# Gate products spread between the level products of a chunked recurrence

**Profiler page.** How to read it: one execution, slowest core, us unless ns; L and a number is a source line. 1 busy time by engine, 2 the same in 40 slices (tenths; PEclk the granted TensorE clock), 3 DMA queues, 4 the chain that set the end, 5 groups by cost and what they waited for, 6 DMA issues and landing times.

```text
span 1731.8 us, 26337 instructions
## 1 busy us (share of the span) xinstructions
PE 1562.4 (90%) x10902; PEld 1085.2 (63%) x10902; DVE 813.4 (47%) x1679; ACT 384.3 (22%) x954; POOL 2.2 (0%) x6
## 2 busy tenths in 40 slices
PE   9999999999999999999999999999999666666566
PEld 5877888884487787888647878999853111112111
DVE  5666567665576664765646468564431000000001
ACT  4263131110225522311102571112111000000001
POOL 0000000000000000000000000000000000000000
PEclk9999999999999999999999999999999878878876
DMA  9324335344442252553543322121999999999997
GB/s 392 136 74 155 137 122 212 148 192 170 190 187 98 84 184 74 189 193 146 194 175 146 122 108 89 52 76 51 375 377 370 427 425 423 424 425 425 425 421 311
DMA packets 50050, 386.37 MB, mean 223 GB/s; under 512 B 5648, under 2 KB 6160, under 8 KB 10384
## 3 DMA queue, kind: packets, MB, share of 16 engines
q1 hardware_dynamic: 47952, 375.16, 54.5%
q10 hardware_dynamic: 1984, 9.57, 1.4%
HBM read 383.65 MB, written 1.05 MB: 222 GB/s over the span
## 4 chain that ended last, share of the span: by engine, by line
PE 74%; DMA 20%; DVE 2%; ACT 2%; SPq 1%; issue 1%; DVEq 0%; ACTq 0%
PE ps L239 54%; DMA arena<-in_stream 12%; DMA par<-in_stream 4%; PE ps L2380 3%; PE ps L1129 2%; DMA ring<-in_stream 2%; PE ps L1617 2%; DMA const<-in_stream 2%; PE ps L243 1%; PE ps L1257 1%; PE ps L1217 1%; PE ps L776 1%; PE ps L1274 1%; SPq L3783 1%; PE ps L1718 0%
## 5 line engine op out<-in xcount | busy, mean ns | idle before, releaser
L239 PE MATMUL ps<-arena 128*128 128x256 f32 (+4 forms) x2364 | 527.0, 484 | 77.7 <-DMA arena<-in_stream 68.9
L239 PEld LDWEIGHTS ps<-arena 128*128 128x128 f32 (+1 forms) x2364 | 309.5, 172 | 256.9 <-issue 121.2
L239 PE MATMUL ps<-ring,arena 128*128 128x256 f32 (+5 forms) x1172 | 329.9, 524 | 39.4 <-DMA ring<-in_stream 34.2
L239 PEld LDWEIGHTS ps<-ring,arena 128*128 128x128 f32 (+1 forms) x1172 | 179.9, 177 | 160.8 <-issue 80.4
L239 PE MATMUL ps<-arena,ring 128*128 128x256 f32 (+1 forms) x1140 | 233.4, 352 | 0.4 <-DVE small L1146 0.3
L239 PEld LDWEIGHTS ps<-arena,ring 128*128 128x128 f32 x1140 | 190.5, 191 | 29.8 <-issue 10.4
L3062 DVE TENSOR_TENSOR arena<-arena,ps 128x512 f32<-128x512 f32 x8 | 5.5, 688 | 302.4 <-PE ps L2840 302.4
L2840 PE MATMUL ps<-arena 128*32 128x512 f32 x218 | 134.3, 746 | 0.0
L239 PE MATMUL ps<-arena,spare 128*128 128x128 f32 x510 | 65.5, 278 | 0.0
L1164 ACT ACTIVATE arena<-arena,small 128x256 f32<-128x256 f32 x112 | 55.7, 498 | 44.1 <-DVE small L1146 44.0
L239 PEld LDWEIGHTS ps<-arena,spare 128*128 128x128 f32 x510 | 60.4, 192 | 0.7
(11 more groups left out here) (473 smaller groups left out, 1979.4 us busy)
## 6 DMA issues: line engine op xcount, KB each, us to landing
ring<-in_stream SPq DMA_DIRECT2D x131, 1024.0 KB, 4.9
arena<-in_stream SPq DMA_DIRECT2D x111, 1024.0 KB, 15.9
arena<-in_stream SPq DMA_DIRECT2D x24, 2048.0 KB, 36.3
ring<-in_stream SPq DMA_DIRECT2D x12, 2048.0 KB, 31.4
spare<-in_stream SPq DMA_DIRECT2D x5, 2048.0 KB, 39.4
par<-in_stream SPq DMA_DIRECT2D x8, 1024.0 KB, 38.8
const<-in_stream SPq DMA_DIRECT2D x8, 1024.0 KB, 38.7
spare<-in_stream SPq DMA_DIRECT2D x6, 1024.0 KB, 8.9
```

The costliest lines, as they stand in the source:

```text
L239: ins = self.pe.e.matmul(out, lhsT, rhs, start=start, stop=stop)
```

**Timings so far.**

| what | value |
|---|---|
| median of three runs | 1734.81 us |
| profiled execution, its own time | 1733.58 us |
| its span | 1731.8 us |
| TensorE busy | 1562.4 us (90%) |
| VectorE busy | 813.4 us (47%) |
| ScalarE busy | 384.3 us (22%) |
| chain that ended last | PE 74%, DMA 20% |
| levels 1 to 5 of both halves (first to last start of a level product) | 1067.6 to 1187.9 us |
| DMA in the last twelve of 40 slices | 370 to 427 GB/s, the very last 311 |
| granted TensorE clock in the recurrence | 1.00 |

**Task.**

```python
def step(state, inp):
    r_t, w_t, k_t, v_t, kk_t, a_t = inp
    sa = jnp.einsum('dbhij,dbhj->dbhi', state, -kk_t)
    state = (state * w_t[..., None, :] + sa[..., :, None] * (kk_t * a_t)[..., None, :]
             + v_t[..., :, None] * k_t[..., None, :])
    return state, jnp.einsum('dbhij,dbhj->dbhi', state, r_t)
...
_, ys = lax.scan(step, state0, inputs)      # 2 directions x 8 heads, 256 tokens, 64x64 states
...
gates = jax.nn.sigmoid(p_gate).reshape(B, S, N_BRANCH, D)
merged = (gates[:, :, 0] * (y_a @ w_branch_rwkv[l]) + gates[:, :, 1] * (y_b @ w_branch_pool[l])
          + gates[:, :, 2] * (y_c @ w_branch_attn[l]))
```

**Modification.** The 14 gate products ahead of levels 1 to 5 become six ahead of the level and two at each of four places inside it: behind each of the two P groups, and, for each direction, between the two later groups (in level 5, ahead of the only one). The number of gate products and their order among themselves stay.

```diff
-FILL_PRODUCTS, FILL_FIRST, FILL_LEVEL, FILL_STATE = 7, 10, 14, 7
+FILL_PRODUCTS, FILL_FIRST, FILL_LEVEL, FILL_BETWEEN, FILL_STATE = 7, 10, 6, 2, 7
...
                 else:
                     level_product(p, pe, p.act_tiles, n, e, p.Pb[e], p.X[e])
                     p.mark[f"P{e}"] = p.act_tiles.opened
+                    gate_fill_pe(p, pe, w, FILL_BETWEEN)
             for e in range(2 if n else 0):
                 pe.e.wait_ge(p.act_tiles.drained, p.mark[f"P{e}"])
 
 
                 if n < 5:
                     level_product(p, pe, p.dve_tiles, n, e, p.XT[e], p.Pb[e])
+                gate_fill_pe(p, pe, w, FILL_BETWEEN)
                 level_product(p, pe, p.dve_tiles, n, 1 - e, p.Pb[e], p.XT[e])
```

**Forecast.** The prediction took TensorE as the bound in the levels; 38 trips at 0.17 us (6.5 us) and 0.6 us of mask waits made about 7 us slower, forecast 1741 us, range 1735.5 to 1746.

**Effect.** Change in run time: +0.59%.

The kernel after took 1742.62 us (median of 6 runs, 1741.68 to 1744.48) beside 1732.16 us for the kernel before (6 runs, 1730.74 to 1735.43). The ratio is 1.0059, 95% interval 1.0048 to 1.0070: 10.2 us slower (8.3 to 12.1). The profiled execution took 1741.68 us.

What follows compares the result with a forecast made beforehand.

Steps and rivals of the forecast that it cites:

- The bound: In the levels TensorE is busy for all of 12.00 us, leaving no idle time for gate products to fill.
- The count of trips: Extra trips from level products to gate products and back: four in levels 1 to 4, three in level 5, 38 in all.
- The price of a trip: TensorE going from level products to gate products and back: estimated 0.17 us a trip, bounds 0.08 to 0.25.
- breaks inside the fill: Breaks within the gate products before a level, counted together with one trip in the 0.28 us left of 9.04 us.
- The wait at level 1: With six products ahead instead of fourteen, the second group asks for its mask about 0.3 us early, twice: 0.6 us.
- The way to the other side: In the levels, gate weight loads hide under level products, trips cost nothing, short stalls vanish: 1732.5 us; faster by over 0.2%: 0.08.
- The delay at the end: Tail transfers start when the recurrence leaves and fill the DMA until the end, so a delay passes through: about 7 us.

**Why the prediction was right.**

The main cause: in the levels, the steps by which the recurrence's small matrices are inverted, TensorE had no idle time that the gate products, its fill work, could use, and each trip from the level products (64x64 weights) to gate products (128x128) and back costs it 0.305 us. The change makes 38 more of them, 38 x 0.305 = 11.6 us; measured were 10.2 us (8.3 to 12.1), 1732.16 to 1742.62 us.

**The bound.** The prediction said that TensorE is busy throughout the levels and waits for no other engine there, so the same matmuls in another order can only gain or lose at the borders. This held: 10902 matmul records before and after, no wait at a level product after, VectorE and ScalarE busy as before, a granted clock of 1.00 in the levels of both kernels, and a level that takes 10.29 us instead of 9.04.

**The count of trips.** 38 was right and is what the time follows. With one gate product at each of the four places instead of two, the same trips and half of the moved products, the kernel was 11.6 us slower than before. With the eight moved products in one place, one trip more in a level and ten in all, it was 3.1 us slower.

**The price of a trip** was the term that was mis-sized. The prediction worked out 0.28 us for all that one level of before had beyond its records, then charged only 0.17 to a trip, with bounds of 0.08 to 0.25, and left the rest to breaks inside the fill. The trip is the whole of it, above the upper bound: 1.69 us from group to group, less 0.94 for the level records and 0.444 for the gate records, is 0.305; with one product, 1.47 - 0.94 - 0.222 = 0.31. At 0.17 the sum was 6.5 us for the trips and about 7 in all, 30% short of 10.2. That the forecast of 1741 us came so near 1742.62 was luck: it started from a median of 1734.81, above the 1732.16 measured with more runs.

**The wait at level 1.** The prediction added 0.6 us because the second mask would come too late with fewer gate products ahead of the level. That did not occur: the two gate products between the two groups cover it; the mask ends at 1066.03 and the second group starts at 1066.13. The wait is real where they don't stand there: with all eight moved products in one place, behind both groups, TensorE waited 0.53 us at that place in the first half, 1.1 us in both.

**The way to the other side**, which the prediction named as the strongest, was that weight loads of gate products hide under level products and short stalls go away. The loads don't hide: the load of the first gate product begins at 1067.18, together with its matmul and 0.15 us after the start of the last level product, whereas inside a run of gate products it begins 0.11 us ahead of its matmul. Short stalls that the spreading could have taken away were 0.8 us once and about 0.27 us in a level of 9.31; they are absent after, and 11.6 less these is 10.5 us, near the measured 10.2. They are absent also with the eight products in one place, so the spreading isn't needed for that; each kernel has one trace, and whether every execution of the kernel before has them is not shown.

**The delay at the end.** From the last level product's start to the end it was 1731.8 - 1187.9 = 543.9 us before and 1739.9 - 1197.2 = 542.7 us after. The last level product starts 9.3 us later, and the weight transfers behind it gave back at most 1.2 us of that, less than the runs of one kernel differ (1730.74 to 1735.43 us before). So the delay passed through, as the prediction said.

**What the trip is.** It isn't a matter of the gates' buffers, sums or weights: an additional product with constant 128x128 weights and 128 columns at the 38 places, with no gate product moved, cost 21.3 us, of which its records are 8.4. It isn't that a product stands between the groups: one of the level products' own shape (64x64 weights, 32 columns) at the same places cost 5.0 us, 0.11 us each. It isn't the number of columns either: with 128x128 weights and those 32 columns a product added 0.45 us while the clock was full. Nor is it mainly the size of the load: with weights of 64 columns instead of 128 the cost was 18.2 us, and the period from group to group fell only from 1.47 to 1.42 us. What is left when the shape of the weights' tile changes, about 0.25 us, fits an engine that finishes the products of one shape before it takes up the next; this is argued from the starts of records, as the profile models their ends. A level record is 0.22 us long and the next level record follows after 0.03; a gate record follows the last level record after 0.15 us. Behind a product with 128 columns, whose record is 0.05 us longer, it is 0.20 us in the kernel before, so a longer product ahead hides nothing. The Trainium skill, page "TensorEngine Tiling (Array Packing)", section "Key Properties", says that switching the tiling mode drains the engine. The traces agree in that each switch of shape costs time and that the next shape's start moves with the end of the record ahead (0.15 and 0.20 us); the drain itself is not seen in them. The price here is 0.305 us for the way there and back, of which the load in the open is a part. How that divides between the two switches and the loads was not measured apart.

**What to carry to other kernels.**

Before work is spread to fill waits, look whether the engine has any there: products that stand between small ones of another tile shape pay for each switch, here 0.305 us there and back whether one or two products make the trip. Keep products of one tile shape together, and where a wait has to be covered put the fill in as few places as cover it. A price taken from the rows of one border (period less records) should be used whole, not divided by guess.

**What was not expected of the hardware.**

The granted clock fell inside the levels when the additional product had 128x128 weights and 32 columns: 0.72 to 0.86 in the mean of nine of the eleven stretches of 12 us in the levels (1.00 and 0.97 in the others), that is partly at 1.2 and partly at 2.4 GHz, while TensorE's records cover 12.00 of 12.00 us. Before it first fell the engine had run three groups of a level with such a product behind each, at 1.39 us a period; a little later 32 level records took 1.92 us instead of 1.12. Three of the ten levels (from 1111.09, 1121.95 and 1182.70 us) ran through at the full clock with the same products, so these alone don't say when it falls; the cause is open. The run was 39.7 us slower than the kernel before, where 38 x 0.45 = 17 us would have been due at the full clock. With 128 columns at the same places, and with 64-column weights too, the clock stayed at 1.00.

An additional product of the levels' own shape cost 0.11 us, more than two of the 0.03 us steps at which the levels' records follow one another. Why is not shown.
